# Grouped-query attention: order of the turns' groups and the engines that copy them

## The edit

The second group of a pair's turns stands directly behind the scores of the next pair, ahead of the values' product; the third stands behind that product, and the modulation slot behind the turns. VectorE copies the first and second group, ScalarE the third. This order holds where the pair whose scores are made is a grouped-query pair; elsewhere only the engines that copy a grouped-query pair's groups change. The loops of VectorE and ScalarE are the same text and take the new owners from `EVICTS`.

```diff
-EVICTS = {"na": "AV", "ctx": "V", "gqa": "VAV"}
+EVICTS = {"na": "AV", "ctx": "V", "gqa": "VVA"}
...
                         turn(i - 1, ready[:1])
                     if i < NP:
                         scores(i)
-                    if not wide:
+                    if wide:
+                        turn(i - 1, ready[1:2])
+                    else:
                         turn(i - 1, ready[:1])
                     if i >= 2:
                         weigh(i - 2)
+                    if wide:
+                        turn(i - 1, ready[2:])
                     if i < NP and i % 2 == 0:
                         lm, tile = mods[slot - SLOT0[l, "mod_rest"]]
                         mod_slot(slot, tile, lm, i == 0)
                         slot += 1
-                    turn(i - 1, ready[1:])
+                    if not wide:
+                        turn(i - 1, ready[1:])
                 mod_turn()
```

## The program it belongs to

```python
def softmax_attn(q, k, v):
    s = jnp.einsum('bgrqd,bgkd->bgrqk', q, k).astype(jnp.float32) * SCALE
    p = jax.nn.softmax(s, axis=-1).astype(v.dtype)
    return jnp.einsum('bgrqk,bgkd->bgrqd', p, v)

def gqa_latent(q, k_all, v_all):
    b, g, r, s, d = q.shape
    nb = s // Q_BLOCK
    qb = q.reshape(b, g, r, nb, Q_BLOCK, d).transpose(3, 0, 1, 2, 4, 5)
    o = lax.map(lambda qblk: softmax_attn(qblk, k_all, v_all), qb)
    return o.transpose(1, 2, 3, 0, 4, 5).reshape(b, g, r, s, d)

for l in range(DEPTH):
    ...
    mod = silu_c @ w_mod[l] + b_mod[l]
    ...
    ya = merge_heads(na_latent(qa, ka, va, ka_c, va_c, bias, row_idx))
    ...
    ob = gqa_latent(qb.reshape(b, GQA_KV_HEADS, GQA_REP, s, HEAD_DIM), k_all, v_all)
    yb = merge_heads(ob.reshape(b, GQA_Q_HEADS, s, HEAD_DIM))
```

## Where the time went without the edit

| | before |
|---|---|
| time, median of 3 runs | 3014.22 us (3012.02 to 3015.49) |
| time of the profiled execution | 3013.59 us |
| its span | 3011.8 us |
| TensorE matmul busy (PE) | 2888.2 us, 96% |
| ScalarE busy (ACT) | 971.3 us, 32% |
| VectorE busy (DVE) | 959.8 us, 32% |
| GpSimd busy (POOL) | 826.1 us, 27% |
| mean granted TensorE clock | 0.982 |

### Profiler output for the unedited kernel

One profiled execution on the slowest core, in us unless ns is written; L12 is line 12 of the kernel. 1 busy time (PEld: TensorE's weight loads), 2 busy tenths in 40 slices (PEclk: granted clock), 3 DMA queues, 4 the chain that ended last, 5 costly groups with the idle time before them and its releaser, 6 DMA issues.

```text
span 3011.8 us, 40993 instructions
## 1 busy us (share of the span) xinstructions
PE 2888.2 (96%) x16528; PEld 2163.8 (72%) x16528; DVE 959.8 (32%) x1437; ACT 971.3 (32%) x1708; POOL 826.1 (27%) x648
## 2 busy tenths in 40 slices
PE   8999889999999999999988999999999999999998
PEld 6887668888888888878766777888864654444446
DVE  3505551123111121151354123212367532232325
ACT  3225452123221122242544223222355431221216
POOL 2323222334222222443222445444430300000003
PEclk7999999999999999999999999999999999999999
DMA  5124321211121221212321222232221359999991
GB/s 211 56 67 160 111 92 63 63 63 57 57 66 53 70 70 47 68 60 81 130 99 57 98 84 84 89 100 98 91 90 42 147 230 402 408 400 409 408 367 65
DMA packets 60682, 407.56 MB, mean 135 GB/s; under 512 B 7008, under 2 KB 7408, under 8 KB 16528
## 3 DMA queue, kind: packets, MB, share of 16 engines
q1 hardware_dynamic: 58400, 397.96, 35.4%
q0 software_dynamic: 1872, 6.72, 0.6%
q10 hardware_dynamic: 288, 1.16, 0.1%
HBM read 403.71 MB, written 2.10 MB: 135 GB/s over the span
## 4 chain that ended last, share of the span: by engine, by line
PE 82%; issue 8%; POOL 3%; ACT 3%; DVE 3%; DMA 1%; SPq 0%; POOLq 0%; DVEq 0%; ACTq 0%
PE ps L647 46%; PE ps L1200 7%; PE ps L1223 4%; PE ps L891 3%; POOL half_slots L1836 3%; PE ps L918 3%; PE ps L872 3%; PE ps L1242 2%; PE ps L678 2%; PE ps L1166 2%; PE ps L657 2%; PE ps L705 1%; PE ps L1278 1%; PE ps L1055 1%; DMA mod_head_low<-stream 1%
## 5 line engine op out<-in xcount | busy, mean ns | idle before, releaser
L647 PE MATMUL ps<-h_parts,half_slots 128*128 128x512 f32 (+1 forms) x5520 | 1067.5, 355 | 15.0 <-POOL half_slots L1836 14.6
L647 PEld LDWEIGHTS ps<-h_parts,half_slots 128*128 128x128 f32 x5520 | 906.6, 189 | 173.4 <-issue 13.7
L1836 POOL TENSOR_TENSOR half_slots<-ring,half_slots 128x1024 fp32r<-128x1024 f32 (+3 forms) x276 | 590.7, 2141 | 1101.6 <-ACT half_slots L1344 1101.2
L1344 ACT ACTIVATE half_slots<-ring 128x1024 fp32r<-128x1024 f32 (+3 forms) x276 | 263.2, 955 | 1251.9 <-PE ps L647 1239.1
L647 PE MATMUL ps<-hidden_parts,half_slots 128*128 128x512 f32 (+1 forms) x1584 | 305.1, 355 | 0.0
L647 PEld LDWEIGHTS ps<-hidden_parts,half_slots 128*128 128x128 f32 x1584 | 261.0, 188 | 43.6
L647 PE MATMUL ps<-y_parts,half_slots 128*128 128x512 f32 (+1 forms) x1152 | 229.2, 359 | 9.9 <-DVE y_parts L2189 9.7
L1200 PE MATMUL ps<-second_block,scratch 128*64 128x512 f32 x1024 | 223.3, 594 | 2.0 <-ACT scratch L1735 1.4
L647 PEld LDWEIGHTS ps<-y_parts,half_slots 128*128 128x128 f32 x1152 | 192.7, 191 | 44.4 <-issue 11.7
L1200 PEld LDWEIGHTS ps<-second_block,scratch 128*64 128x64 f32 x1024 | 74.6, 137 | 143.3 <-issue 143.3
L2242 DVE TENSOR_TENSOR first_block<-ps,first_block 128x768 f32<-128x768 f32 (+1 forms) x44 | 36.3, 824 | 428.5 <-PE ps L647 413.6
(11 more groups left out here) (348 smaller groups left out, 3191.4 us busy)
## 6 DMA issues: line engine op xcount, KB each, us to landing
second_block<-experts SPq DMA_DIRECT2D x192, 1024.0 KB, 9.1
ring<-stream SPq DMA_DIRECT2D x138, 1024.0 KB, 4.9
ring<-stream SPq DMA_DIRECT2D x16, 768.0 KB, 4.2
ring<-stream SPq DMA_DIRECT2D x16, 640.0 KB, 3.9
ring<-stream SPq DMA_DIRECT2D x16, 512.0 KB, 3.7
mod_head_low<-stream SPq DMA_DIRECT2D x6, 1024.0 KB, 19.6
first_block<-bias POOLq DMA_DIRECT2D x16, 384.0 KB, 4.4
second_block<-w_gate SPq DMA_DIRECT2D x4, 1024.0 KB, 5.9
```

Of the source, the lines that this page charges most:

```text
L647: last = nc.tensor.matmul(ps[s % 2][:, a:b], part(x, s)[:, k, :], parts[y][:, tile + k, a:b], start=start and k == 0 and n == 0, stop=stop ...
L1344: act.activation(part(0, s), raw_half(s), ACT.Copy).then_inc(hi_done, 1)
L1836: nc.gpsimd.tensor_tensor(part(1, s), raw_half(s), part(0, s).bitcast(fp32), ALU.subtract)\
```

## Forecast, written ahead of the run

The prediction took TensorE to bound the attention loops. Of 32.6 us of its waits for ScalarE at the turns it took off 28, left some 4 for handoffs, and expected 2986 us, with a range of 2981 to 2998.

## Timing with the edit

Change in run time: -1.1%.

| | before | after |
|---|---|---|
| time, median of 4 runs | 3013.12 us (3009.99 to 3015.49) | 2978.61 us (2977.14 to 2981.27) |
| ratio, with its 95% interval | | 0.9887 (0.9870 to 0.9904) |
| time of the profiled execution | 3013.59 us | 2981.27 us |
| its span | 3011.8 us | 2979.5 us |
| TensorE matmul busy (PE) | 2888.2 us | 2889.3 us |

The kernel is faster by 34.5 us of the medians, 1.1%; that is 2.4 us under the low end of the range. The two profiled spans differ by 32.3 us.

A forecast was written before the change was run, and what follows sets the result against it.

The forecast's parts named there:

- this cycle: Grouped-query turns: second exponential waits for the late groups, ScalarE's copy for that exponential, TensorE for the copy, 1.28 us idle.
- the second exponential would no longer wait for the turns: ScalarE in grouped-query iterations: with the second group turned before the values' products, the exponential no longer waits for it.
- VectorE's chain: Two reductions and the copy on VectorE free the bank's half 4.42 us behind the first group, about 4.56 with handoff.
- ScalarE's copy of the third group: Behind the exponentials on ScalarE: claimed to be wanted only in the next iteration; no size given.
- the size of the saving: TensorE's idle ahead of the grouped-query turns: 28 us of the 32.6 us listed would go.
- The residue: Idle left ahead of the grouped-query turns: some 4 us for handoffs in the tied iterations.
- a tie: Iterations without a modulation slot: VectorE's release of the bank's half, about 4.56 us, ties with TensorE's own 4.58 us.

## Looking back

### Why the prediction was right in its direction and too small in its size

**The main cause.** TensorE transposes ("turns") the exponentials of a grouped-query pair in three groups, each into one of two halves of a bank, the turn bank. The first group of a pair's turns needs the half of the turn bank that the second group of the pair before occupies. Before the change that half came free late for two reasons at once: the second group stood last in TensorE's order, and ScalarE copied it, behind both exponentials in its queue. TensorE waited 32.6 us for this, 1.28 us in nearly every grouped-query iteration of the second layer. The change takes away both reasons, and 2.9 us of idle ahead of the turns remain. With the new order of the groups alone the kernel took 2990.9 us and with the new owners of the copies alone 2991.7 us, against about 3012 us of the kernel before on the same chip; together they give 2978.6 us. So both are needed: in the second layer the next first group still waited 0.68 us for ScalarE with the order alone, in iterations without a modulation slot (a piece of another product, which TensorE makes in every second iteration), and 0.44 us for VectorE with the owners alone, with and without a slot.

The Trainium skill ("TensorE: Matmul & The Clock Gate", Part 1, "Architectural detail") says that ScalarE and VectorE take their instructions strictly first in, first out. The trace agrees: with the order alone the group was turned at 1528.84 us and copied only at 1531.70, behind the second exponential, which started at 1530.83 and took 0.89.

**What the prediction had right.** It named this cycle, said that the second exponential would no longer wait for the turns, that the copy would pass to VectorE's chain, and that ScalarE's copy of the third group is wanted only in the next iteration. The profile after shows each of them. The place of the modulation slot was no term of its sum, and with the slot put back ahead of the third group the kernel took 2979.9 us.

**The step that failed: the size of the saving.** The prediction took 28 us off, all of it from one listed wait, the 32.6 us of idle ahead of the turns, and put every other effect of that wait on TensorE at nothing without a reason. Both parts of the step were off, and the second weighs more: even with no residue left at all the sum would have given about 2981.6 us, not 2978.6.

*The residue.* The prediction summed VectorE's chain to 4.56 us, called it a tie with TensorE's own 4.58 us in an iteration without a slot, and left some 4 us of waits for handoffs there. The tie itself was read rightly: with one more reduction ahead of VectorE's copy, which delayed it by 1.12 us, the iteration grew by 1.05, so the chain ends 0.07 us ahead of TensorE's own work. But a tie with even that much to spare cost nothing: in the second layer's tied iterations no wait is left but one of 0.19 us in the first of them. The 4 us were an allowance that no row had asked for. Of the 2.9 us that do remain, 2.5 are of another kind, four waits of 0.62 us in the first layer, one for each run of grouped-query pairs:

```profile
325.25 0.63 PE L891 MATMUL ps<-cst,first_block 128*128 128x128 f32 x4 [0.62 <-DVE first_block L2139]
```

There the values' product is that of a context pair and takes 0.66 us instead of 1.53, so TensorE is through earlier and has to wait for the copy.

*What the sum left out.* Before the change TensorE's scores in the first layer also waited for the exponential, 0.70 us four times; this row of the waits between 318 and 450 us is gone after the change:

```profile
PE ps L872 <- ACT first_block L1465: 2.8, 4, 0.7
```

The same row stands with the new owners of the copies alone and is gone with the new order alone, so it is the order that takes these waits away. And in the profiled execution of the kernel before, one of four like stretches of the first layer ran at a lower granted clock, 0.67, behind a wait of 1.70 us:

```profile
326.80:332.00 5.20, 5.14 (x45) 4.37 (x45) 2.51 (x3) 1.18 (x3) 1.20 (x3) 0.67 0.02 3
```

From the first group of turns to the product of the modulation slot (L705) TensorE took 5.62 us there and 4.02 in the next such stretch, 1.6 us more:

```profile
326.86 0.63 PE L891 MATMUL ps<-cst,first_block 128*128 128x128 f32 x4 [1.70 <-ACT first_block L1453]
332.48 1.07 PE L705 MATMUL ps<-ring,sc 128*32 128x256 f32 x16
...
359.38 0.63 PE L891 MATMUL ps<-cst,first_block 128*128 128x128 f32 x4 [1.70 <-ACT first_block L1453]
363.40 1.07 PE L705 MATMUL ps<-ring,sc 128*32 128x256 f32 x16
```

So the two stages together gave 32.65 us where 28 had been forecast: 1.8 us more from the turns (29.8), 2.8 from the scores and 1.6 from the stretch at the lower clock, less a remainder of some 1.5 us that came back elsewhere, 0.8 of it in longer waits ahead of the last values' products. The rest of the miss lies between runs: the kernel before measured 3013.1 us beside the change where 3014.2 had been the base of the sum, and the medians differ by 34.5 us, 1.9 more than the two stages of the profiled executions, of which that of the changed kernel, at 2981.27 us, was the slowest of its four. The low end of the range, 2981 us, was about the base less the whole listed wait; a range had to allow for the waits that this wait drags along.

### What to carry to other kernels

When a buffer's half comes free late, look at both ends of its release: where the producing instruction stands in its engine's order, and behind what the releasing copy stands in the copying engine's order. Mending one end here gave 20 to 21 us, mending both 33 to 34. A tie read from start-to-start times in a timeline needed no allowance on top here: 0.07 us to spare was enough, and most of what did remain came from iterations of another shape. The idle time listed ahead of one operation is not the most that can be gained: here it fell by 29.8 us and the two stages by 32.65, as the same delay held up other work too.

### What the runs showed of the hardware

With one more VectorE reduction ahead of its copy of the second group, each of the four waits of 1.75 us ahead of the first layer's grouped-query turns was followed by a stretch with a mean granted clock of 0.58 to 0.61; two 64x512 matmuls of the scores took 0.63 us there and 0.39 at the full clock. Waits of 1.70 us in the same place in the kernel before were followed by a stretch at 0.67 once of four times and by one at 1.00 the other three, and waits of 1.55 us, with TensorE's new order but the old owners of the copies, by 1.00 all four times. Each count is from one profiled execution. From the first group of turns until the values' product was through TensorE took 5.26 us in such a stretch (324.75 to 330.01) against 3.75 in the changed kernel (325.25 to 329.00), so four stretches cost some 6 us beside the waits themselves: a delay of 1.13 us (1.75 against 0.62) was followed by another 1.51 us each time. The Trainium skill ("TensorE: Matmul & The Clock Gate", Part 1, "What's actually happening") says that TensorE's clock has two levels, 1.2 and 2.4 GHz, and that how busy TensorE has lately been decides between them. The trace agrees: the stretches follow a wait of TensorE, and 0.58 to 0.61 of the full speed are means of stretches that lie mostly at the lower level and partly at the full one.
